# The first expert's weighted rows added on GpSimd instead of VectorE, in the last stage of a hybrid decoder step

## The edit

In the last stage GpSimd now computes, for blocks 1 to 4, the first expert's rows times their weight (in place in `yg`) and then adds them to `x2`, and signals each block on a new semaphore; VectorE waits for it before it adds the second expert's rows. Block 0 stays as it was. To keep the number of semaphores, `rtab_set` of the setup stage is merged into `lt_done`, whose counts rise by one.

```diff
         @block.gpsimd
             further_blocks(pool, further)
+            for n in range(1, NT):
+                R = rows_of[n]
+                pool.wait_ge(yg_in[n], 16)
+                step(pool.tensor_scalar(yg[0:R, n, 0, :], yg[0:R, n, 0, :], wts[0:R, n, 0:1], None, ALU.mult))
+                pool.tensor_tensor(x2[0:R, n, :], yg[0:R, n, 0, :], x2[0:R, n, :], ALU.add).then_inc(s_yo_half, 1)
...
         @block.tensor
-            pe.wait_ge(s_rtab_set, 1)
+            pe.wait_ge(s_lt_done, 1)
             mm(PB[7][0:SH, 0:384], rtab, relm[:, 0:384], start=True, stop=True).then_inc(s_rel_ps, 1)
-            pe.wait_ge(s_lt_done, 16)
+            pe.wait_ge(s_lt_done, 17)
...
         @block.vector
-            dve.memset(rtab[32:33, :], 1.0).then_inc(s_rtab_set, 1)
+            dve.memset(rtab[32:33, :], 1.0).then_inc(s_lt_done, 1)
...
-            dve.wait_ge(s_rtab_set, 1)
+            dve.wait_ge(s_lt_done, 1)
...
                 dve.wait_ge(yg_in[n], 16)
-                step(stt(x2[0:R, n, :], yg[0:R, n, 0, :], wts[0:R, n, 0:1], x2[0:R, n, :], ALU.mult, ALU.add))
+                if n:
+                    dve.wait_ge(s_yo_half, n)
+                else:
+                    step(stt(x2[0:R, n, :], yg[0:R, n, 0, :], wts[0:R, n, 0:1], x2[0:R, n, :], ALU.mult, ALU.add))
                 stt(x2[0:R, n, :], yg[0:R, n, 1, :], wts[0:R, n, 1:2], x2[0:R, n, :], ALU.mult, ALU.add).then_inc(s_yo_acc, 1)
```

More of the change, by code:

```diff
@@ L367, in program @@
         s_yo_acc = sem("yo_acc")
+        s_yo_half = sem("yo_half")
         s_yo_fin = sem("yo_fin")
@@ L372, in program @@
         s_mT_act = sem("mT_act")
-        s_rtab_set = sem("rtab_set")
         s_passed = sem("passed")
```

## The program it belongs to

```python
# after both branches:  x = x + mixed @ w_out
wts  = softmax(top2_logits) * gval          # two weights per token
y    = sum over k of expert_k(token) * wts[token, k]
x    = x + y
out  = x * rsqrt(mean(x * x) + EPS) * norm_final_w
```

## Baseline

| | us |
|---|---|
| median of 3 runs | 1599.27 |
| lowest, highest | 1593.62, 1603.06 |
| span of the profiled execution | 1591.2 |
| last scatter issued by GpSimd | 1560.85 |
| five loads issued from | 1564.12 |
| first pass of VectorE on them | 1569.44 |
| last pass of VectorE starts | 1587.48 |
| VectorE busy, whole span | 827.7 (52%) |
| GpSimd busy, whole span | 245.4 (15%) |

### Profiler output for the unedited kernel

One profiled execution on the slowest core, in us unless ns is written; L12 is line 12 of the kernel. 1 busy time (PEld: TensorE's weight loads), 2 busy tenths in 40 slices (PEclk: granted clock), 3 DMA queues, 4 the chain that ended last, 5 costly groups with the idle time before them and its releaser, 6 DMA issues.

```text
span 1591.2 us, 20952 instructions
## 1 busy us (share of the span) xinstructions
PE 1370.8 (86%) x6824; PEld 784.8 (49%) x6824; DVE 827.7 (52%) x1742; ACT 333.2 (21%) x901; POOL 245.4 (15%) x356
## 2 busy tenths in 40 slices
PE   5899989999999999999998699669688877877881
PEld 4548557576584674755756565423233322322320
DVE  1296685874867858758588413553223222222325
ACT  3123223232221232312223211101111110111112
POOL 2210121111201211112102100013111111111100
PEclk9999999999999999999999879789899998989996
DMA  8921030310211302103011341359999999999984
GB/s 194 163 54 42 29 94 2 80 41 28 56 38 35 87 15 67 41 28 80 14 37 33 152 153 40 148 229 412 418 411 399 416 401 418 392 378 419 407 348 183
DMA packets 126884, 277.85 MB, mean 175 GB/s; under 512 B 21500, under 2 KB 95158, under 8 KB 102134
## 3 DMA queue, kind: packets, MB, share of 16 engines
q1 hardware_dynamic: 103990, 196.21, 34.1%
q10 hardware_dynamic: 10704, 66.06, 11.4%
q0 software_dynamic: 12160, 15.19, 3.0%
HBM read 272.43 MB, written 30.62 MB: 190 GB/s over the span
## 4 chain that ended last, share of the span: by engine, by line
PE 49%; DMA 20%; DVE 19%; issue 8%; ACT 4%; ACTq 0%; DVEq 0%; SPq 0%; POOLq 0%; POOL 0%
DMA arena<-in_w_up 18%; PE PB L1522 10%; PE PB L1161 7%; DVE arena L1696 5%; PE PB L1155 5%; DVE arena L1668 4%; PE PB L1111 4%; PE PB L1427 3%; PE PB L1239 2%; PE PB L1267 2%; PE PB L1542 1%; PE PB L1132 1%; PE PB L1361 1%; PE PB L1088 1%; PE PB L1322 1%
## 5 line engine op out<-in xcount | busy, mean ns | idle before, releaser
L1522 PE MATMUL PB<-arena 128*64 128x512 f32 x1024 | 264.0, 663 | 77.6 <-DMA arena<-in_w_up 69.1
L1522 PEld LDWEIGHTS PB<-arena 128*64 128x64 f32 x1024 | 76.4, 151 | 237.4 <-issue 147.7
L2045 DVE TENSOR_SCALAR arena<-arena 128x256 f32<-128x256 f32 x32 | 9.5, 296 | 325.7 <-ACT arena L996 325.6
L1155 PE MATMUL PB<-arena 128*128 128x384 f32 x512 | 171.2, 488 | 6.5 <-DVE arena L1669 6.5
L1161 PE MATMUL PB<-arena 128*128 128x128 f32 x1280 | 165.2, 284 | 6.2 <-ACT arena L874 5.5
L1137 PE MATMUL PB<-arena 128*128 128x512 f32 x384 | 169.1, 596 | 0.0
L1161 PEld LDWEIGHTS PB<-arena 128*128 128x128 f32 x1280 | 154.8, 197 | 14.0 <-ACT arena L874 7.4
L935 ACT ACTIVATE arena<-PB 128x512 f32<-128x512 f32 (+3 forms) x116 | 60.0, 521 | 407.8 <-PE PB L1530 208.8
L1542 PE MATMUL PB<-arena 128*64 128x512 f32 x512 | 119.9, 611 | 13.9 <-issue 10.2
L1155 PEld LDWEIGHTS PB<-arena 128*128 128x128 f32 x512 | 95.4, 190 | 70.8 <-DVE arena L1669 7.6
L1137 PEld LDWEIGHTS PB<-arena 128*128 128x128 f32 x384 | 71.6, 190 | 88.0 <-issue 87.5
(11 more groups left out here) (436 smaller groups left out, 1990.3 us busy)
## 6 DMA issues: line engine op xcount, KB each, us to landing
arena<-in_w_gate SPq DMA_DIRECT2D x64, 1024.0 KB, 11.2
arena<-in_w_down SPq DMA_DIRECT2D x64, 1024.0 KB, 17.6
arena<-in_w_up ACTq DMA_DIRECT2D x60, 1024.0 KB, 14.7
arena<-in_w_in SPq DMA_DIRECT2D x58, 512.0 KB, 6.3
Sb<-in_state_dn SPq DMA_DIRECT2D x8, 512.0 KB, 4.0
out<-Sb POOLq DMA_DIRECT2D x8, 512.0 KB, 3.9
arena<-in_w_out SPq DMA_DIRECT2D x1, 4096.0 KB, 12.4
arena<-in_w_up SPq DMA_DIRECT2D x4, 1024.0 KB, 8.1
```

The costliest lines, as they stand in the source:

```text
L1155: last = mm(gate_bank[(n + 1) % 2][0:R, 0:3 * P], hT[:, c, n * P:n * P + R], wrow[:, c, :, :].rearrange("p g k -> p (g k)"), start=c == 0, ...
L1522: last = mm(gu_bank[a][half[k], :], xT[:, a, c, half[k]], wgu[a][:, k, :, c, :], start=c == 0, stop=c == KC - 1)
```

## Expected

VectorE was taken to bound the last stage; four GpSimd pairs of 3.7 us from 1572 would end near 1586.8, 2.4 us past 1584.43, so 1599.3 + 2.4, about 1602 us; range 1595 to 1608 us.

## On the chip

The edit cost 0.58% of the run time.

| | before | after |
|---|---|---|
| median of 17 runs each, us | 1595.63 | 1605.24 |
| lowest, highest, us | 1588.26, 1603.06 | 1600.18, 1614.31 |
| span of the profiled execution, us | 1591.2 | 1601.0 |
| five loads issued from, us | 1564.12 | 1564.31 |
| last pass of VectorE starts, us | 1587.48 | 1597.20 |

The changed kernel is slower by little, and clear of the noise: the ratio of its time to that of the kernel before is 1.0058, 95% interval 1.0040 to 1.0077. The medians are 1605.24 - 1595.63 = 9.6 us apart, and the bold row differs by 32.89 - 23.36 = 9.5 us. The last stage thus accounts for the whole difference. It is taken from the trace of one execution and does not see the scatter of 10 us and more that whole runs have; in a second trace with the last stage of the kernel before it was 23.28 us.

A forecast was written before the change was run, and what follows sets the result against it.

The forecast's parts named there:

- A loss of over 0.5%: Whole kernel: forecast outcome of being slower than the kernel before by over 0.5%, chance 0.11.
- no change within 0.5%: Whole kernel: forecast outcome of a time within 0.5% of the kernel before, chance 0.85.
- the path: Last stage: arrival of block 1's rows, four GpSimd pairs, one VectorE pass, ScalarE, the final pass; fourth pair ends near 1586.8.
- the last second weighting: Last stage, VectorE adding block 4's second expert: forecast to start near 1586.8 and not at 1584.43, 2.4 us later.
- Merging the semaphores: Setup stage: the merged semaphore was said to order the same things, leaving the rest as before.
- the price of a pair: Last stage, one GpSimd product and addition with semaphores: some 3.7 us, between 3.2 and 4.5.
- The product with a scalar per row: Last stage, GpSimd's product over 1,024 columns: estimated at 1.5 to 2 us, from 0.44 us for 32 columns.
- the addition: Last stage, GpSimd's two-operand pass over 1,024 columns: priced from one taking 1.90 us with one operand broadcast.
- the way to the other side: Last stage: GpSimd slows beside VectorE; at 5.8 us a pair, 1610 us, slower by 0.7%; over 0.5% slower had chance 0.11.
- nothing is gained: Last stage: a GpSimd pair, some 3.7 us, equals VectorE's three passes of a block, 3.7 us, so the period stays.

## Looking back

### Why the prediction was right in its range and its direction, and wrong in its size

- The prediction was 1602 us, 2.4 us above the kernel before, with a range of 1595 to 1608 us. The measured 1605.24 us lies in the range, but the kernel lost 9.6 us, four times what was forecast (1.0058, interval 1.0040 to 1.0077). That the range held is in part luck: the sum started from 1599.3 us, the median of three runs, where seventeen runs gave 1595.63 us. With the measured 5.5 us a pair in place of 3.7 us the same sum would have given about 1609 us, above the range. A loss of over 0.5% had been given a chance of 0.11 and no change within 0.5% one of 0.85; the interval reaches across that border, with its middle on the less likely side.
- **Main cause: four serial pairs of GpSimd passes, product and addition, that take 5.5 us each (5.24 us of it the bare price) and take the place of passes of VectorE that cost 1.25 us each.** In the changed kernel they fill the chain from 1572.10 to 1594.06 us, 22.0 us; VectorE in the kernel before needed 3.7 us a block for all three of its passes. The last stage grew from 23.4 to 32.9 us by it.
- Right: the path. It was said to be arrival of block 1's rows, four pairs, one pass of VectorE, ScalarE, the final pass, beginning near 1572 us. The trace has exactly that, from 1572.10 us, and from the last second weighting to the last pass it takes 3.05 us as before. Merging the semaphores was said to be free: alone it gave a ratio of 1.0002 (0.9982 to 1.0021).
- **Wrong: the price of a pair, one product and one addition on GpSimd, given as 3.7 us (3.2 to 4.5).** Left undisturbed, with VectorE taking its second tensor from PSUM, a pair took 5.24 us. The product with a scalar per row had been estimated at 1.5 to 2 us from a pass over 32 columns (0.44 us) and took 2.84 us; the addition had been put at 1.90 us after a pass with a broadcast operand and took 2.34 us, both its tensors being full. The difference, 4 x (5.24 - 3.7) = 6.2 us, is most of the 7.3 us by which the last second weighting was misplaced (from 1586.8 to 1594.15 us). For the addition the slope was in the trace of before: passes that read two tensors took 0.45 us over 128 columns and 1.27 us over 512, which comes to 1.27 + 512 x 0.82 / 384 = 2.36 us over 1,024. For the product there was no row with many columns.
- The other 1.0 us of the four pairs is the exclusion of the two engines: where both read SBUF and VectorE reads two tensors from it, the pass begun later waits. The forecast had such a slowing as the way to the other side, with a pair of 5.8 us. A pair came to 5.5 us, near that number but for another reason: of the excess over 3.7 us, 1.8 us, 1.5 us was price.
- Not foreseen: that the exclusion alone defeats the idea. With the product left out, so that GpSimd did only four additions of 2.34 us, the last stage took 26.8 us against 23.4 us before, although VectorE had four passes less. With GpSimd doing three pairs that nobody reads, beside VectorE's unchanged fifteen passes, it took 31.8 us. With only block 4 on GpSimd it took 25.1 us, with half the columns of blocks 1 to 4 28.3 us. In the changed kernel itself the exclusion is small because VectorE mostly stands and waits (12.4 us of the stage for GpSimd).
- The statement that nothing is gained since a pair equals VectorE's period of 3.7 us thus put the break-even in the wrong place: it took the passes as running side by side, and in these runs they held each other up wherever VectorE read two tensors from SBUF.

### What to carry to other kernels

Idle time of GpSimd was no spare capacity for a stage that VectorE bounds with passes over two SBUF tensors: the two take turns, and an addition of 1,024 columns already running on GpSimd took 2.07 us of VectorE's time, where a pass moved over saves 1.25 us. Price a moved pass by a row of the same form and the same number of columns (one-tensor or two-tensor, broadcast or full), and where there is none, by the slope between two rows and not by the shortest one. If GpSimd must work beside VectorE, one of VectorE's two tensors in PSUM frees both: such a pass over 512 columns took 0.75 us with and without GpSimd beside it, and GpSimd's passes kept their 2.34 and 2.85 us.

### What the runs showed of the hardware that was not expected

- On GpSimd the pass with one tensor is dearer than the one with two: 2.84 us (product with a scalar per row) and 2.77 us (with a constant) over 1,024 columns, against 2.34 us for two full tensors and 1.89 us for one full and one broadcast. The Trainium skill, GPSIMD Engine Reference, in "Engine selection", has two-input operations at about half VectorE's speed, and one-input ones at roughly line rate. On the first the traces agree: 2.34 us against 1.27 us. On the second they do not: 2.84 us, over twice the 1.28 us that VectorE takes for a pass of two tensors over as many columns.
- How long GpSimd keeps VectorE out depends on the form. A two-tensor addition cost a pass of VectorE 2.07 us, nearly its whole 2.34 us; the product with a scalar, 2.84 us long, only 0.78 us, and it did not disturb the VectorE pass that came after (1.27 us). The Trainium skill, SBUF - State Buffer, in "SBUF: two separate sides", says that whichever of the two instructions starts first has the shared ports for its whole length and the other is blocked. For the addition that is close to what the traces show; for the product, in the changed kernel, VectorE's pass ended at 1579.55 us and GpSimd's at 1580.20 us, so it was not blocked to the end. Why the product holds VectorE up for so short a part was not tested.
- GpSimd's passes cost the same for 32 rows as for 128: 2.83 and 2.84 us for the product, 2.33 and 2.34 us for the addition.
